# Output-weight low parts moved from the vector engine to Pool, and masks moved behind the key and value stacks, in a two-layer recurrent decoder step

## Chip, cores and metric

The kernel is one program on one core of a Trainium2 chip. The metric is the device time of one execution, in microseconds (us). PE is the matrix engine, DVE the vector engine, ACT the scalar engine, Pool the GpSimd engine and SP the engine that issues the DMA transfers. Each engine works through its own list of instructions in order, and waits on semaphores that other engines count up.

## Reference: what is computed

One step of a decoder with two layers, for a prompt group (1040 rows: 16 meta tokens and 1024 tokens) and a sample group (8 sequences of 4 tokens) that share the weights. Layer one has mLSTM matrix-memory heads beside RG-LRU channel blocks, layer two has gated linear attention (GLA) heads. The last operation of both layers is the output projection, cut down to:

```python
mix = jnp.concatenate([hm, hl], axis=-1)          # layer one: 2048 features
out = jnp.einsum('ble,ed->bld', mix, w_out)       # w_out: 2048 x 1024
y = x + _rmsnorm(out, post_g)
...
o = _head_norm(o, g_norm_g, G_HEADS) * jax.nn.silu(r)   # layer two: 2048 features
out = jnp.einsum('ble,ed->bld', o, w_out)
y = x + _rmsnorm(out, post_g)
```

The recurrences run over chunks of the sequence and carry a state from chunk to chunk; for the samples a state per sequence and head is read, used and written back.

## The kernel before, in words

Each layer has a stage that projects and one that mixes. The change touches the two mixing stages, `stage_mix_a` (tiles with the prefix ma_) and `stage_mix_c` (prefix mc_).

**Steps.** A mixing stage has 36 steps, `NSTEP = 4 * NC`: nine chunks of 128 tokens by four heads. In step n, PE runs `part_a(n + 1)` (transposes and scores of the next head), the first half of the output products of the step before, `out(n - 1, 0)`, then the work of one sample state, `unit`, then `out(n - 1, 1)`, `part_c(n)` (transposes of the normed head) and `part_b(n + 1)` (products with values, keys and state). The other engines follow in the same order of steps.

**Weights in two parts.** Every product of the output projection is made of three matmuls on fp32r numbers: high part by high part, high by low, low by high. The weights are 16 tiles of 128 x 1024. ACT rounds a tile to its high part (`split_w_hi`, L1406), and then the low part is raw minus high. It is made by DVE for the first two tiles of a group of four (`split_w_lo`, L1416, one instruction of 1024 columns for a tile) and by Pool for the other two (`split_w_lo_pool`, L1424, four instructions of 256 columns for a tile). Group 0 is made ahead of the step loop; group n + 1 is made at the end of step n, for n = 0, 1, 2. After that all weights are there, and they are used again for each chunk.

**The low part of the mix.** Pool also makes the low part of what the weights are multiplied with. In stage A `lru_lo(n)` (L2237) must be done before `out(n, 0)`, and `lo_head(n)` (L2232) before `out(n, 1)`; `next_q` (L2242, L2244) lies between the two. In stage C `lo(n)` (L3154) must be done before `out(n, 0)`. Ahead of it, Pool scales the recurrent state of the head (`scale_state`, L3147), makes `sample_head` (L3161) or a `stack_lo` (L3193) and `next_q`. In stage C, ACT's `stack_hi(1, 0)` of step 1 waits for `sample_head(1)` by Pool.

**The start of stage C.** Six stacks of sample keys and values are split, ACT the high part (`stack_hi`, L2978), Pool the low part (`stack_lo`), and turned by PE (`first_turn`, L2806). Pool makes two of them, then clears a tile and makes two masks (13 linked instructions, L3198 to L3210), then the other four, `first_q` (four short instructions) and the weights of group 0. DVE waits for all 13 (`dve.wait_ge(pool_chain, POOL_LINKS)`) ahead of the step loop; in the loop, the masks are first read in `scores(0)` and `group_keys(0)`.

Of the kernel before, what the change touches and what calls it, by code (L numbers as in the profile page):

```python
# [87 lines left out]
def linker(eng, sem, base=0):  # L88

    k = [0]  # L90

    def link(ins):
        k[0] += 1
        ins.then_inc(sem, 1)
        eng.wait_ge(sem, base + k[0])
    link.count = lambda: k[0]
    return link
# [233 lines left out]
class Projection:  # L331
# [40 lines left out]
    def products(self, pe, n, s, half, hooks):  # L372

        pe.wait_ge(self.w_lo_ready, n + 1)
        if not (isinstance(n, int) and n < 2):
            pe.wait_ge(self.psum_free[s], half)
        for k in range(KT):
            if k in hooks:
                hooks[k]()
            for j, (w, x) in enumerate(self.passes(s)):  # L380
                for t in range(3):
                    ins = pe.matmul(self.ps[:, 3 * s + t, 0:TC], w[:, k, :], x[:, k, t * TC:(t + 1) * TC],  # L382
                                    start=(k == 0 and j == 0), stop=(k == KT - 1 and j == 2))
        ins.then_inc(self.gemm_done, 1)
# [854 lines left out]
class OutProjection:  # L1239
# [54 lines left out]
    def split_w_lo(self, dve, k):  # L1294
        for j, e in enumerate(self.order[4 * k:4 * k + 4]):
            dve.wait_ge(self.w_hi_ready, 4 * k + j + 1)
            dve.tensor_tensor(self.w_lo(e), self.raw(e), self.w_hi[:, e, :].bitcast(F32), ALU.subtract
                              ).then_inc(self.w_ready, 1)
# [56 lines left out]
class OutRing:  # L1355
# [54 lines left out]
            self.split_w_hi_one(act, k, j)  # L1410

    def split_w_lo(self, dve, k):
        for j in range(2):
            e = self.order[4 * k + j]
            dve.wait_ge(self.w_hi_ready, 4 * k + j + 1)
            dve.tensor_tensor(self.w_lo(e), self.raw(e), self.w_hi[:, e, :].bitcast(F32), ALU.subtract  # L1416
                              ).then_inc(self.w_ready, 1)

    def split_w_lo_pool(self, pool, k):
        for j in range(2, 4):  # L1420
            e = self.order[4 * k + j]
            pool.wait_ge(self.w_hi_ready, 4 * k + j + 1)
            for cols in (slice(q * D // 4, (q + 1) * D // 4) for q in range(4)):
                ins = pool.tensor_tensor(self.w_lo(e)[:, cols], self.raw(e)[:, cols], self.w_hi[:, e, cols].bitcast(F32), ALU.subtract)  # L1424
            ins.then_inc(self.w_ready_pool, 1)
# [13 lines left out]
    def products(self, pe, ps, n, tiles, freed, new_w):  # L1439

        if new_w:
            at = self.order.index(tiles[0][1])
            pe.wait_ge((self.w_ready, self.w_ready_pool)[at % 4 // 2], at // 4 * 2 + 2)
        for half in range(2):
            cols = slice(half * 512, half * 512 + 512)
            if freed:
                pe.wait_ge(self.out_read, freed - 1 + half)
            for i, e in tiles:
                w_hi, w_lo, at = self.w_hi[:, e, cols], self.w_lo(e)[:, cols], 4 * (n % 2) + i
                first, last = e == self.order[0], e == self.order[-1]  # L1450
                if n < 8 * H:
                    for j, (m, w) in enumerate(((self.m_hi, w_hi), (self.m_hi, w_lo), (self.m_lo, w_hi))):
                        ins = pe.matmul(ps[:, 6 + half, :], m[:, at, :], w, start=first and j == 0, stop=last and j == 2)  # L1453
                else:
                    for j, w in enumerate((w_hi, w_lo)):
                        ins = pe.matmul(ps[0:64 + LAST, 6 + half, :], self.m_hi[:, at, 0:64 + LAST], w,  # L1456
                                        start=first and j == 0, stop=last and j == 1)
            if half == 0 and last:
                ins.then_inc(self.m_used, 1)
        return ins  # L1460
# [1120 lines left out]
def stage_mix_c(nc, S, scr_d, w_early, w_late, post_d, x_d, y_d, s0_d, out_sp, out_ss, first):  # L2581


    with ExitStack() as ctx:
# [50 lines left out]
        pool_chain = sem("mc_pool_chain")  # L2635
# [32 lines left out]
        def where(n):  # L2668

            return n // H, n % H, P if n < 8 * H else TAIL  # L2670

        def unit_of(n):

            u = n - 1
            return u if 0 <= u < UNITS else None

        def early_aux(n):

            if n == 0:
                return ("scores", 0)  # L2680
            g, j = (n - 2) // 8 + 1, (n - 2) % 8
            if n < 2 or g >= H or j == 7:
                return None
            return ("turn", g, j) if j < 6 else ("scores", g)
# [14 lines left out]
        with nc.Block() as block:  # L2699
# [334 lines left out]
            def _(dve):  # L3034
# [3 lines left out]
                def part_a(n):  # L3038
                    c, h, rows = where(n)
                    dve.wait_ge(turned, n + 1)  # L3040
                    if n:
                        dve.wait_ge(b_done, n)
                    k, x = ps[0:rows, 0, P:P + 256], ps[0:rows, 0, 0:rows]
                    dve.tensor_copy(kh[0:rows, :], k).then_inc(k_chain, 1)
                    mask = S.mask_one[0:rows, 0:rows]
                    dve.tensor_tensor(sc[0:rows, 0:rows], x, mask, ALU.mult).then_inc(sc_chain, 1)
                    dve.tensor_tensor(sh[0:rows, 0:rows], x, mask, ALU.mult).then_inc(sc_chain, 1)
                    dve.wait_ge(k_chain, n + 1)
                    dve.tensor_tensor(kl[0:rows, :], k, kh[0:rows, :].bitcast(F32), ALU.subtract)
                    dve.wait_ge(sc_chain, 2 * n + 2)  # L3050
                    dve.tensor_tensor(sl[0:rows, 0:rows], sc[0:rows, 0:rows], sh[0:rows, 0:rows].bitcast(F32), ALU.subtract
                                      ).then_inc(sc_ready, 1)
                    dve.wait_ge(v_ready, n + 1)
                    dve.tensor_tensor(vl[0:rows, :], ps[0:rows, 1, :], vh[0:rows, :].bitcast(F32), ALU.subtract).then_inc(vl_ready, 1)
# [34 lines left out]
                def scores(g):  # L3089
                    dve.wait_ge(aux_done, aux_at["scores", g] + 1)  # L3090
                    for i in range(2):
                        ins = dve.tensor_tensor(ss[g % 2][i * NS:(i + 1) * NS, 0:NS], AUX[0:NS, 0:NS], mask_s[:], ALU.mult)
                    ins.then_inc(aux_read, 1)
# [14 lines left out]
                                      ALU.mult).then_inc(mp_ready, 1)  # L3108
                part_a(0)
                O.split_w_lo(dve, 0)  # L3110
                dve.wait_ge(pool_chain, POOL_LINKS)
                for n in range(NSTEP):
                    c, h, rows = where(n)
                    u = unit_of(n)
                    add_state(n)
                    if n + 1 < NSTEP:
                        part_a(n + 1)
                    if early_aux(n) and early_aux(n)[0] == "scores":
                        scores(early_aux(n)[1])
                    if n == 0:  # L3120
                        group_keys(0)
                    if u is not None:
                        update(u)
                        if u + 1 < UNITS:
                            group_keys(u + 1)
                    if late_aux(n):
                        mix_samples(late_aux(n)[1])
                    part_m(n)
                    if h == 0 and c:
                        O.post_dve(dve, ps, c - 1)  # L3130
                    if u is not None and u % NSEQ == NSEQ - 1:
                        sum_samples(u // NSEQ)
                    if n < UNITS:
                        sample_state_lo(n)
                    if n + 1 < H:
                        O.split_w_lo(dve, n + 1)
# [4 lines left out]
            def _(pool):  # L3141
# [43 lines left out]
                def stack_lo(g, j):  # L3185

                    p = 6 * g + j
                    pool.wait_ge(stk_hi, p + 1)
                    if j < 2:
                        dst, x = stk[p % 2][:, 2 * NS:3 * NS], kg[:, j, :]  # L3190
                    else:
                        dst, x = stk[p % 2][:, NS:2 * NS], hs_in[g % 2][:, 2 + j, :]
                    pool.tensor_tensor(dst, x, stk[p % 2][:, 0:NS].bitcast(F32), ALU.subtract).then_inc(stk_ready, 1)  # L3193
                sample_head(0)
                for j in range(2):
                    stack_lo(0, j)
                link = linker(pool, pool_chain)
                link(pool.memset(qm[:].bitcast(F32), 0.0))  # L3198
                for t in range(3):
# [10 lines left out]
                link(pool.affine_select(out=part, in_=part, compare_op=ALU.is_ge, fill=0.0,  # L3210
                                        base=0, pattern=[[-SLEN, NSEQ], [0, SLEN]], channel_multiplier=1))
                assert link.count() == POOL_LINKS
                for j in range(2, 6):
                    stack_lo(0, j)
                first_q()
                O.split_w_lo_pool(pool, 0)
                for n in range(NSTEP):
# [17 lines left out]
POOL_LINKS = 13  # L3235
# [169 lines left out]
```

## Time and profile before

| | us |
|---|---|
| median of 3 runs | 2122.22 (2121.11 to 2123.66) |
| the profiled execution | 2119.16 |
| its span, first to last instruction | 2117.4 |
| stage A, recurrence and output projection | about 696 to 1085 |
| stage C, the same | about 1653 to 2117 |

The profile is of one execution. Times in it count from the first instruction of the span. A row of a timeline has the start, the length, engine, line, operation, output and inputs, and in brackets how long the engine sat idle before it and what ended that.

### The profile page before, as it was taken

The numbers are of one execution on the slowest core, as the hardware profiler recorded it, in microseconds if no ns is written. First come the engines' busy times: TensorE is split into PE (matmuls) and PEld (weight loads), VectorE is DVE, ScalarE is ACT, GpSimd is POOL, SyncE is SP. The second block draws the span as 40 slices with busy tenths as digits, with TensorE's granted clock in tenths as the row PEclk, the third lists the DMA queues.
The fourth block names the chain that finished last, engine by engine and source line by source line (L and its number), as shares of the span: only waits on it lengthen the run. The fifth ranks groups of instructions, "written<-read, shape, count | busy, mean of one in ns | idle before, by whom it ended". The sixth has DMA issues, their size and how long they took to land. (4 is left out here: it accounts for less than half of the span.)

```text
span 2117.4 us, 32898 instructions
## 1 busy us (share of the span) xinstructions
PE 2036.4 (96%) x12606; PEld 1828.8 (86%) x12606; DVE 1312.1 (62%) x2265; ACT 840.1 (40%) x1535; POOL 282.6 (13%) x430
## 2 busy tenths in 40 slices
PE   7999999999999799999969999999999799999998
PEld 7999999999999678788649999999999677777774
DVE  5466676555564776766656557676555566666664
ACT  5555543333231544444355344332211443343333
POOL 0000000000000621211100000000000552323222
PEclk9999999999999899999979999999999899999999
DMA  4111133352333654565332332444333544545442
GB/s 139 56 65 54 65 95 92 122 162 89 116 101 101 234 161 149 162 170 152 103 114 75 93 91 83 140 133 132 123 93 105 199 152 169 179 160 180 159 153 72
DMA packets 209222, 264.36 MB, mean 125 GB/s; under 512 B 48228, under 2 KB 156004, under 8 KB 207032
## 3 DMA queue, kind: packets, MB, share of 16 engines
q1 hardware_dynamic: 209080, 262.42, 39.2%
q8 instruction: 95, 1.56, 0.3%
q14 instruction: 47, 0.39, 0.1%
HBM read 172.39 MB, written 89.99 MB: 124 GB/s over the span
## 5 line engine op out<-in xcount | busy, mean ns | idle before, releaser
L568 DVE TENSOR_TENSOR pa_stage<-pa_ps,pa_stage 128x536 f32<-128x536 f32 x110 | 77.1, 713 | 122.9 <-PE pa_ps L535 110.0
L568 DVE TENSOR_TENSOR pc_stage<-pc_ps,pc_stage 128x536 f32<-128x536 f32 x110 | 77.1, 713 | 94.4 <-PE pc_ps L535 73.5
L382 PE MATMUL pa_ps<-a_XT_hi,pa_w_hi 128*128 128x358 f32 x576 | 133.2, 340 | 0.3 <-PEq L201 0.3
L382 PE MATMUL pa_ps<-a_XT_hi,pa_w_lo 128*128 128x358 f32 x576 | 125.9, 327 | 0.0
L382 PE MATMUL pa_ps<-a_XT_lo,pa_w_hi 128*128 128x358 f32 x576 | 125.8, 326 | 0.0
L535 PE MATMUL pc_ps<-c_XT_hi,pc_w_hi 128*128 128x268 f32 x384 | 110.2, 287 | 0.0
L535 PE MATMUL pa_ps<-a_XT_hi,pa_w_lo 128*128 128x268 f32 x384 | 110.1, 287 | 0.0
L535 PE MATMUL pc_ps<-c_XT_hi,pc_w_lo 128*128 128x268 f32 x384 | 110.1, 287 | 0.0
L535 PE MATMUL pc_ps<-c_XT_lo,pc_w_hi 128*128 128x268 f32 x384 | 110.1, 287 | 0.0
L535 PE MATMUL pa_ps<-a_XT_lo,pa_w_hi 128*128 128x268 f32 x384 | 110.0, 287 | 0.0
L535 PE MATMUL pa_ps<-a_XT_hi,pa_w_hi 128*128 128x268 f32 x384 | 109.8, 286 | 0.0
L1453 PE MATMUL mc_ps<-mc_wout_hi,mc_mix_hi 128*128 128x512 f32 x256 | 105.7, 413 | 1.2 <-POOL mc_mix_lo L3154 1.2
L382 PEld LDWEIGHTS pa_ps<-a_XT_hi,pa_w_hi 128*128 128x128 f32 x576 | 100.2, 189 | 5.9 <-issue 0.6
L1453 PE MATMUL ma_ps<-ma_wout_hi,ma_mix_hi 128*128 128x512 f32 x256 | 104.7, 409 | 0.1
L1453 PE MATMUL mc_ps<-mc_wout_hi,mc_mix_lo 128*128 128x512 f32 x256 | 100.8, 394 | 0.0
L1453 PE MATMUL mc_ps<-mc_wout_lo,mc_mix_hi 128*128 128x512 f32 x256 | 100.7, 393 | 0.0
L1453 PE MATMUL ma_ps<-ma_wout_hi,ma_mix_lo 128*128 128x512 f32 x256 | 100.4, 392 | 0.0
L1453 PE MATMUL ma_ps<-ma_wout_lo,ma_mix_hi 128*128 128x512 f32 x256 | 99.9, 390 | 0.0
L382 PEld LDWEIGHTS pa_ps<-a_XT_hi,pa_w_lo 128*128 128x128 f32 x576 | 99.6, 189 | 0.0
L382 PEld LDWEIGHTS pa_ps<-a_XT_lo,pa_w_hi 128*128 128x128 f32 x576 | 99.4, 189 | 0.0
L3147 POOL TENSOR_TENSOR mc_state<-mc_state,gf 128x512 f32<-128x512 f32 x72 | 74.8, 1060 | 98.2 <-DVE mc_state L3062 98.2
L382 PE MATMUL pc_ps<-c_XT_hi,pc_w_hi 128*128 128x358 f32 x384 | 84.4, 328 | 0.3 <-PEq L201 0.3
(589 smaller groups left out, 6120.2 us busy)
## 6 DMA issues: line engine op xcount, KB each, us to landing
pa_w_raw<-in_w_a SPq DMA_DIRECT2D x57, 512.0 KB, 4.6
pc_w_raw<-in_w_c SPq DMA_DIRECT2D x49, 512.0 KB, 4.8
scr_c<-pc_stage SPq DMA_DIRECT2D x48, 512.0 KB, 3.2
scr_a<-pa_stage SPq DMA_DIRECT2D x40, 512.0 KB, 3.2
mc_sample_state<-in_s SPq DMA_DIRECT2D x32, 512.0 KB, 4.6
out_s_s<-mc_sample_state SPq DMA_DIRECT2D x32, 512.0 KB, 2.7
ma_sample_state<-in_c SPq DMA_DIRECT2D x32, 257.0 KB, 4.1
out_c_s<-ma_sample_state SPq DMA_DIRECT2D x32, 257.0 KB, 3.1
```

The source lines that it names most:

```text
L382: ins = pe.matmul(self.ps[:, 3 * s + t, 0:TC], w[:, k, :], x[:, k, t * TC:(t + 1) * TC], start=(k == 0 and j == 0), stop=(k == KT - 1 and ...
L535: ins = pe.matmul(bank[:, half, :], a[:, k, :], b[:, k, cols], start=(k == 0 and j == 0), stop=(k == KH - 1 and j == 2))
L568: dve.tensor_tensor(dst, self.out(p, product), x, ALU.add).then_inc(self.added, 1)
L1453: ins = pe.matmul(ps[:, 6 + half, :], m[:, at, :], w, start=first and j == 0, stop=last and j == 2)
L3147: ins = pool.tensor_tensor(cst[:, h, d, :], cst[:, h, d, :], factor, ALU.mult)
```

## The change

Groups 1 to 3 of the output weights get their low parts from Pool alone, all four tiles; group 0 stays shared. PE's wait follows: for the first two tiles of group 0 it waits for DVE's count, for all others for Pool's. In stage C, Pool makes the four remaining stacks ahead of the cleared tile and the masks, and DVE's wait for the masks comes in step 0 behind `add_state(0)` and `part_a(1)`. Both mixing stages use `OutRing`, so both get the first part.

```diff
     def split_w_lo(self, dve, k):
-        for j in range(2):
+        for j in range(0 if k else 2):
...
     def split_w_lo_pool(self, pool, k):
-        for j in range(2, 4):
+        for j in range(0 if k else 2, 4):
...
-            pe.wait_ge((self.w_ready, self.w_ready_pool)[at % 4 // 2], at // 4 * 2 + 2)
+            if at < 2:
+                pe.wait_ge(self.w_ready, 2)
+            else:
+                pe.wait_ge(self.w_ready_pool, at)
...
                 O.split_w_lo(dve, 0)
-                dve.wait_ge(pool_chain, POOL_LINKS)
                 for n in range(NSTEP):
...
                         part_a(n + 1)
+                    if n == 0:
+                        dve.wait_ge(pool_chain, POOL_LINKS)
...
                     stack_lo(0, j)
+                for j in range(2, 6):
+                    stack_lo(0, j)
                 link = linker(pool, pool_chain)
...
                 assert link.count() == POOL_LINKS
-                for j in range(2, 6):
-                    stack_lo(0, j)
                 first_q()
```

## Rows read from the trace of the kernel before

**Rows 1.** The page: busy time, share of the span, instructions of each engine.

```profile
PE 2036.4 (96%) x12606; PEld 1828.8 (86%) x12606; DVE 1312.1 (62%) x2265; ACT 840.1 (40%) x1535; POOL 282.6 (13%) x430
```

**Rows 2.** Stretch, length, busy us (count) of PE, PEld, DVE, ACT, Pool; PE clock, DMA share, GB/s.

```profile
757.84:850.00 92.16, 90.48 (x479) 74.17 (x480) 66.03 (x192) 39.44 (x122) 16.68 (x35) 1.00 0.54 160
...
1728.00:1850.00 122.00, 121.99 (x574) 91.37 (x573) 76.22 (x146) 46.84 (x112) 38.37 (x58) 1.00 0.51 172
```

**Rows 3.** PE's timeline, stage A.

```profile
744.37 0.41 PE L1835 MATMUL ma_ps<-ident,ma_normed 128*128 128x128 f32 x2 [1.87 <-DVE ma_sample_state L2069]
...
747.81 0.48 PE L1453 MATMUL ma_ps<-ma_wout_hi,ma_mix_hi 128*128 128x512 f32 x1
```

**Rows 4.** PE's timeline, stage C.

```profile
1662.14 0.31 PE L2806 MATMUL mc_ps<-ident,mc_stack 128*96 128x128 f32 x1 [2.05 <-POOL mc_stack L3193]
...
1675.17 0.48 PE L1453 MATMUL mc_ps<-mc_wout_hi,mc_mix_hi 128*128 128x512 f32 x1
...
1693.89 0.31 PE L2883 MATMUL mc_ps<-ident,mc_stack 128*96 128x128 f32 x1 [0.89 <-DVE mc_scores_lo L3051]
...
1716.15 0.47 PE L1453 MATMUL mc_ps<-mc_wout_hi,mc_mix_hi 128*128 128x512 f32 x1
```

**Rows 5.** The tile wout_lo: durations in ns, min/median/max, and starts.

```profile
L1424 POOL TENSOR_TENSOR ma_wout_lo<-wout_a_early,ma_wout_hi x16: 721/740/1023, 703.1 to 720.5; 128x256 fp32r<-128x256 f32 x16
...
L1416 DVE TENSOR_TENSOR ma_wout_lo<-wout_a_early,ma_wout_hi x4: 1223/1226/1230, 699.9 to 714.3; 128x1024 fp32r<-128x1024 f32 x4
...
L1424 POOL TENSOR_TENSOR mc_wout_lo<-wout_c_early,mc_wout_hi x16: 719/729/1722, 1665.4 to 1682.3; 128x256 fp32r<-128x256 f32 x16
```

**Rows 6.** The same view for L1424 alone: stretch, length, Pool busy, clock, DMA.

```profile
1676.10:1683.00 6.90, 6.88 (x8) 1.00 0.35 134
...
715.00:721.30 6.30, 6.19 (x8) 1.00 1.00 400
```

**Rows 7.** ACT's timeline, stage A, the high parts of group 1.

```profile
712.08 3.88 ACT L1406 ACTIVATE ma_wout_hi<-wout_a_early 128x1024 fp32r<-128x1024 f32 x4
```

**Rows 8.** Pool's timeline, stage A, steps 0 and 1.

```profile
711.73 0.72 POOL L2232 TENSOR_TENSOR ma_mix_lo<-ma_mix_plain,ma_mix_hi 128x256 fp32r<-128x256 f32 x1 [2.02 <-ACT ma_mix_hi L1973]
715.09 6.19 POOL L1424 TENSOR_TENSOR ma_wout_lo<-wout_a_early,ma_wout_hi 128x256 fp32r<-128x256 f32 x8 [2.64 <-ACT ma_wout_hi L1406]
721.24 0.78 POOL L2237 TENSOR_TENSOR ma_mix_lo<-ma_hl,ma_mix_hi 128x256 fp32r<-128x256 f32 x1
...
722.30 0.21 POOL L2244 TENSOR_TENSOR ma_q_masked<-ma_sample_in,ma_q_masked 128x8 fp32r<-128x8 f32 x1
```

**Rows 9.** Pool's timeline, stage C, from the cleared tile to step 1.

```profile
1656.11 1.00 POOL L3198 MEMSET mc_q_masked<- 128x1088 f32 x1
...
1658.47 1.19 POOL L3204 TENSOR_SCALAR_AFFINE_SELECT mc_mask_keys<-mc_mask_keys 32x8 f32<-32x8 f32 x1
...
1660.79 0.18 POOL L3204 TENSOR_SCALAR_AFFINE_SELECT mc_mask_keys<-mc_mask_keys 32x8 f32<-32x8 f32 x1
...
1661.84 0.46 POOL L3193 TENSOR_TENSOR mc_stack<-first_head_c,mc_stack 128x32 fp32r<-128x32 f32 x2
...
1664.44 0.21 POOL L3166 CAST mc_q_masked<-first_head_c 128x32 fp32r<-128x32 f32 x1
...
1665.42 5.61 POOL L1424 TENSOR_TENSOR mc_wout_lo<-wout_c_early,mc_wout_hi 128x256 fp32r<-128x256 f32 x8
1670.99 2.03 POOL L3147 TENSOR_TENSOR mc_state<-mc_state,gf 128x512 f32<-128x512 f32 x2
1672.99 1.28 POOL L3154 TENSOR_TENSOR mc_mix_lo<-mc_mix_plain,mc_mix_hi 128x512 fp32r<-128x512 f32 x1
...
1685.04 0.30 POOL L3161 TENSOR_TENSOR mc_k_decayed<-mc_sample_in,gf 128x64 f32<-128x64 f32 x1
...
1686.40 1.27 POOL L3154 TENSOR_TENSOR mc_mix_lo<-mc_mix_plain,mc_mix_hi 128x512 fp32r<-128x512 f32 x1
```

**Rows 10.** Busy time by stretch, stage C, as in the rows 2.

```profile
1693.99:1697.37 3.38, 3.38 (x10) 2.60 (x11) 2.02 (x4) 0.42 (x2) 3.38 (x5) 0.53 0.23 95
```

## The prediction

> **What bounds the kernel now.** I read the page first: PE is busy for 96% of the span, Pool for 13% [rows 1]. Taken as averages, that says Pool has room for anything, and it is the wrong figure for this change, which acts only in the first four steps of the two mixing stages. So next come the stretches behind those steps. There PE is busy 90.48 of 92.16 us in stage A and 121.99 of 122.00 us in stage C, at full clock [rows 2]: PE is the bound, Pool is busy 18% and 31%, and whatever delay PE carries out of the first steps stays to the end, since nothing idle is left to absorb more than a few us in A and nothing at all in C.
>
> Then PE's timeline of the first steps. In stage A, PE waits 1.87 us ahead of `part_c` at 744.37 for DVE's update of a sample state, and there is one more such row a step earlier [rows 3]. In the steps 2 and 3 of stage A the bound is DVE's list, with its two low parts at 1.226 us each in it [rows 5]. That is what the first edit removes. In stage C, PE waits 2.05 us for the third stack, which Pool makes only behind the masks [rows 4, 9]; the second edit removes that.
>
> Last, Pool's timeline in the same steps. In stage A, eight pieces take 6.19 us, `lru_lo` 0.78, `next_q` ends at 722.51, and `lo_head` comes behind it [rows 8]. Pool then waits for ACT's high parts, 2.64 us in the row shown, because its first tile is the third of the group. So Pool has a little slack in a step of about 11.4 us (PE's `part_c` at 744.37, the one before 11.37 earlier), and no more than that.
>
> **The change part by part.**
>
> DVE: six times two instructions of 1.22 us leave (groups 1 to 3, both stages), 2.4 us of a step. What that can give in stage A is PE's wait for DVE, 2 x 1.87 = 3.7 us [rows 3], a small rest in step 1 on top; behind it PE's own work is the limit. In stage C it gives nothing of its own as long as PE waits for Pool, which comes next.
>
> Pool: six times eight more pieces. A piece is 0.740 us at the median in A and 0.729 in C, with single ones up to 1.02 and 1.72 [rows 5]; the long ones fall into DVE's big subtractions, two of which leave each step. Eight pieces without such a block took 5.61 us [rows 9], with one 6.88 and 6.19 [rows 6]. Sixteen: 11.2 without, 13.8 at the worst row twice. I take 12.1: 16 x 0.73 = 11.7, and 0.4 for the DVE instructions that stay (the low part of the sample state above all).
>
> Stage A. Pool can start on the group with the first high part and not the third: ACT begins at 712.08 and makes four in 3.88 [rows 7], so the first is ready near 713.15; Pool is free from 712.45 [rows 8]. Pieces to 725.25. `lru_lo(1)` 0.75, `next_q` 0.55 and `lo_head(1)` 0.75 follow: 727.3. Group 2 follows at once, since ACT is ahead: to 739.4, the three to 741.45; group 3 to 753.55, `lru_lo(3)` to 754.3. Pool's step is thus 12.1 + 2.05 = 14.15 us, against 11.37 now and PE's own 9.7. Who is queued behind the pieces: `lru_lo(n)`, for which PE's `out(n, 0)` waits. PE reaches it early in steps 2, 3 and 4 and waits (about 1.7, then 4 to 5 us each). `out(3, 0)` began at 747.81 [rows 3]; it will begin at 754.3: **+6.5**. Both of DVE's 1.87 are inside that wait and bring nothing. Also behind `lru_lo(3)` is SP, whose next load of the recurrence's rows waits for it, and with it the loads for head 6; PE wants those only a step later, so I cost them at nothing, 0 to 1 us if that cover is gone. From step 4 on Pool has no pieces and is ahead again.
>
> Stage C, start. The stacks come ahead of the masks, so PE's 2.05 us go, and the next head's `part_a` starts about 1.9 earlier, near 1662.9. The last stack is ready near 1662.6, not 1664.5. But the masks now stand ahead of `first_q` and the pieces. They took 5.7 us, from 1656.11 to 1661.84 [rows 9], of which two instructions (one of 1.19 shown, another of 1.06) were blocked where like ones take 0.18; so 3.8 to 5.7, and I take 4.0, with DVE mostly idle beside them. 1662.6 + 4.0 + `first_q` 1.0 (1664.44 to 1665.42): group 0 starts at 1667.6 and not 1665.42. DVE's wait for the masks, moved behind `part_a(1)`, is reached near 1667.5 and ends near 1666.6, at 1668.3 by the long bound; only `scores(0)`, `group_keys(0)` and the mix of step 0 are queued behind it, and they have 3 us before Pool asks for the mix. That edit is free under that cover and would cost up to 0.8 without.
>
> Then 5.6 for group 0, 2.03 `scale_state`, 1.28 `lo(0)` [rows 9]: 1676.5. PE's `out(0, 0)` began at 1675.17 [rows 4], so PE, 1.9 earlier at the place, now waits there some 3 us: +1.4 already. Group 1: 12.1, to 1688.6; `scale_state(1)` 2.05, to 1690.7; from `sample_head` to the end of `lo(1)` it was 1685.04 to 1687.67, 2.63 [rows 9] (ACT's stack is queued behind `sample_head`, its high part of the mix behind that, and the high parts of group 2 behind that again, ready near 1693.9): `lo(1)` ends at 1693.3. Group 2 from 1693.9 to 1706.0, then 2.05, a stack and `next_q` 0.7, `lo(2)` 1.3: 1710.0. Group 3 to 1722.1, 2.05, 0.7, 1.3: `lo(3)` ends at 1726.2. `out(3, 0)` began at 1716.15 [rows 4]: **+10.1**. PE waits some 5 us in each of steps 2, 3 and 4. The start's 1.9 us are in the PE wait.
>
> The clock. In stage C, behind waits of which the last is the 0.89 at 1693.89 [rows 4], PE's granted clock is 0.53, which is near the lower of its levels, 1.2 and not 2.4 GHz, over 3.38 us of dense work [rows 10]: 3.38 x 0.47 = 1.6 us lost. After waits of 4 to 5 us I expect that each time. In the middle steps it is lost under Pool's cover (PE has 4 to 5 us there); behind the last wait of each stage it counts: **+3.2** for both, 0 if the clock stays up, 5 if the low stretches run half again as long.
>
> Sum: 6.5 + 10.1 + 3.2 = 19.8 us, by the profiled execution's own time 2119.16 to 2139.0. That execution is 3.06 below the median of the runs; by the median, 2142.0. I say 2141.5.
>
> **Bounds.** Six groups at 11.2 take 5.4 off, at 13.8 put 10.2 on; all of this is on Pool's chain. Clock 0 to 5. Masks at 5.7 put 1.7 on. Taken each at its end that is 2133.5 to 2156; with a half of the block at most, since most DVE work in these steps is short, 2150.
>
> **Rivals.**
> Faster: Pool's extra pieces stay hidden, and DVE's relief shows. For it: Pool's 13% [rows 1], and Pool starts 2 us earlier in a group. It would give 3.7 in A and 1.9 to 3 in C, about 2116. It decides at Pool's step: hidden if four tiles plus 2.05 fit into PE's 9.7 us, a tile under 1.9 us; four pieces take 2.9 [rows 5]. Against it stand 64 recorded pieces. Chance 4%.
>
> No change: a tile on Pool at about twice DVE's price, 2 x 1.22 = 2.44 us; then a group takes 9.8 and not 12.1, six of them 13.8 less, the stalls in A are short and the clock stays up: 16.6 - 13.8 = 2.8, near 2125. Against it: the same rows, 2.4 times and not 2. Chance 3%. The Trainium skill, GPSIMD Engine Reference, section Engine selection, states this price, GpSimd about two times slower than VectorE for elementwise work with two inputs; the trace here shows 4 x 0.740 = 2.96 against 1.226, so the row decides.
>
> Slower by less: PE's delay in A is partly won back in A's 1.7 us of idle per 92 [rows 2], the clock stays up, pieces unblocked: 2127 to 2133.5. Chance 9%.
>
> Slower by more: DVE, no longer held by PE, runs its two-input work into every group, and pieces stretch as in the 6.88 row [rows 6]; above 2150. Chance 10%. The same reference, section Specifications, says that GpSimd's interfaces to SBUF are shared with VectorE and contended by DVE instructions with two SBUF inputs; the 1.72 us piece beside DVE's big subtraction agrees [rows 5].
>
> **How the numbers follow.** Forecast (Pool bound in both stages, 2133.5 to 2150) 74%; the range 2133 to 2150 leaves out some 13% on the slower side split to both ends and the 7% of the other signs. A difference of 0.2%, 4.2 us, is about what a measurement of this kernel can tell from no change. Faster 0.04; same 0.03 and a little of the third rival, 0.04; slower 0.92.
>
> **What the profile after would show.** Right: sixteen pieces in a row of 11.5 to 12.5 us on Pool, six times; PE idle 4 to 5 us ahead of L1453 in steps 3 and 4 of stage A, released by Pool's `ma_mix_lo` or the issue behind it, and some 5 us in stage C, released by L3154; no PE wait for L2069 in those steps; PE's clock near 0.5 for some 3 us behind these waits; `out(3, 0)` near 754.3 in A and about 8 + 10 us later than now in C. DVE's wait for the masks short. Wrong: Pool's pieces faster than 0.7 us, PE's wait still for DVE, or the delay of a stage gone by its end.

## The result, and the profile after

The changed kernel takes 2137.6 us at the median (2135.7 to 2139.7) against 2122.0 us in the same comparison: a ratio of 1.0074, with a 95% interval of 1.0062 to 1.0085. It is 15.6 us slower; forecast were 2141.5 us, in a range of 2133 to 2150. Its profiled execution took 2136.86 us, 17.7 more than that of before, at a mean granted clock of 0.977 and not 0.982.

The page of the kernel after, busy time by engine:

```profile
PE 2043.8 (96%) x12606; PEld 1835.3 (86%) x12606; DVE 1303.5 (61%) x2253; ACT 840.3 (39%) x1535; POOL 314.4 (15%) x478
```

Beside [rows 1], DVE has 12 instructions less and Pool 48 more; Pool's share went from 13% to 15%. From this line nobody would expect 15 us.

The tile of the low parts in the kernel after (durations in ns, min/median/max, then starts), which answers to [rows 5]:

```profile
L1424 POOL TENSOR_TENSOR ma_wout_lo<-wout_a_late,ma_wout_hi x32: 721/732/1182, 726.6 to 751.5; 128x256 fp32r<-128x256 f32 x32
...
L1424 POOL TENSOR_TENSOR mc_wout_lo<-wout_c_early,mc_wout_hi x32: 720/732/1722, 1673.8 to 1705.2; 128x256 fp32r<-128x256 f32 x32
```

A piece costs what it did. So the price per piece is not in question, only where the pieces stand. Pool's timeline in stage A (start, length, what, and in brackets the idle time before it and its releaser), against [rows 8]:

```profile
712.95 11.46 POOL L1424 TENSOR_TENSOR ma_wout_lo<-wout_a_early,ma_wout_hi 128x256 fp32r<-128x256 f32 x16 [0.74 <-ACT ma_wout_hi L1406]
724.37 1.19 POOL L2240 TENSOR_TENSOR ma_mix_lo<-ma_hl,ma_mix_hi 128x256 fp32r<-128x256 f32 x1
...
726.62 12.19 POOL L1424 TENSOR_TENSOR ma_wout_lo<-wout_a_late,ma_wout_hi 128x256 fp32r<-128x256 f32 x16
738.78 0.79 POOL L2240 TENSOR_TENSOR ma_mix_lo<-ma_hl,ma_mix_hi 128x256 fp32r<-128x256 f32 x1
...
740.64 11.56 POOL L1424 TENSOR_TENSOR ma_wout_lo<-wout_a_late,ma_wout_hi 128x256 fp32r<-128x256 f32 x16
752.16 0.72 POOL L2240 TENSOR_TENSOR ma_mix_lo<-ma_hl,ma_mix_hi 128x256 fp32r<-128x256 f32 x1
```

Only ahead of the first group does Pool idle. From there to 752.88 it never stops, and each group is followed by the one instruction, `lru_lo(n)`, for which PE waits. PE's timeline in stage A shows the other side:

```profile
725.61 0.50 PE L1456 MATMUL ma_ps<-ma_wout_hi,ma_mix_hi 128*128 128x512 f32 x1 [0.28 <-POOL ma_mix_lo L2240]
...
739.63 0.79 PE L1456 MATMUL ma_ps<-ma_wout_hi,ma_mix_hi 128*128 128x512 f32 x1 [4.46 <-POOL ma_mix_lo L2240]
...
752.94 0.50 PE L1456 MATMUL ma_ps<-ma_wout_hi,ma_mix_hi 128*128 128x512 f32 x1 [1.29 <-POOL ma_mix_lo L2240]
```

PE's first multiplication of `out(3, 0)` started at 747.81 [rows 3] and starts at 752.94 here: 5.13 us late. PE's waits for DVE's sample state, 4.0 us in the kernel before, are gone in these steps, as the change intends, and 6.0 us of waits for Pool stand in their place.

In stage C PE's timeline reads:

```profile
1659.13 0.66 PE L2795 MATMUL mc_ps<-ident,first_head_c 128*128 128x128 f32 x2 [2.21 <-PEq L2351]
...
1669.08 0.31 PE L2809 MATMUL mc_ps<-ident,mc_stack 128*96 128x128 f32 x1 [0.62 <-POOL mc_stack L3197]
...
1683.67 0.80 PE L1456 MATMUL mc_ps<-mc_wout_hi,mc_mix_hi 128*128 128x512 f32 x1 [6.70 <-POOL mc_mix_lo L3158]
...
1699.35 0.50 PE L1456 MATMUL mc_ps<-mc_wout_hi,mc_mix_hi 128*128 128x512 f32 x1 [2.17 <-POOL mc_mix_lo L3158]
...
1716.39 0.50 PE L1456 MATMUL mc_ps<-mc_wout_hi,mc_mix_hi 128*128 128x512 f32 x1 [4.60 <-POOL mc_mix_lo L3158]
...
1732.27 0.50 PE L1456 MATMUL mc_ps<-mc_wout_hi,mc_mix_hi 128*128 128x512 f32 x1 [0.90 <-POOL mc_mix_lo L3158]
```

The stage's first instruction (the first line) was at 1652.95 in the kernel before:

```profile
1652.95 0.41 PE L2792 MATMUL mc_ps<-ident,first_head_c 128*128 128x128 f32 x2 [2.21 <-PEq L2348]
```

The wait for a stack, 2.05 us [rows 4], is now 0.62, and four waits for Pool's low part of the mix follow, 14.4 us together. `out(3, 0)` was at 1716.15 [rows 4] and is at 1732.27: 16.12 late, of which 6.18 came with the stage's start, so stage C adds 9.94.

Is this lag carried to the end? The kernel before, DVE's timeline, its read of PE's result of the mix in the step after `out(3, 0)` of stage A, in a late step of that stage, in the step after `out(3, 0)` of stage C, and in one of the last steps:

```profile
754.54 0.49 DVE L2095 TENSOR_TENSOR ma_mix_plain<-ma_ps,first_head_a 128x128 f32<-128x128 f32 x2 [1.78 <-PE ma_ps L1835]
...
1024.27 0.49 DVE L2095 TENSOR_TENSOR ma_mix_plain<-ma_ps,first_head_a 128x128 f32<-128x128 f32 x2 [1.41 <-PE ma_ps L1835]
...
1723.88 0.69 DVE L3107 TENSOR_TENSOR mc_mix_plain<-mc_ps,mc_rin 128x512 f32<-128x512 f32 x1 [1.62 <-PE mc_ps L2835]
...
2062.61 0.69 DVE L3107 TENSOR_TENSOR mc_mix_plain<-mc_ps,mc_rin 128x512 f32<-128x512 f32 x1 [1.53 <-PE mc_ps L2835]
```

The same four in the kernel after:

```profile
759.72 0.49 DVE L2098 TENSOR_TENSOR ma_mix_plain<-ma_ps,first_head_a 128x128 f32<-128x128 f32 x2 [1.77 <-PE ma_ps L1838]
...
1029.47 0.49 DVE L2098 TENSOR_TENSOR ma_mix_plain<-ma_ps,first_head_a 128x128 f32<-128x128 f32 x2 [1.41 <-PE ma_ps L1838]
...
1740.00 0.69 DVE L3110 TENSOR_TENSOR mc_mix_plain<-mc_ps,mc_rin 128x512 f32<-128x512 f32 x1 [1.62 <-PE mc_ps L2838]
...
2078.66 0.69 DVE L3110 TENSOR_TENSOR mc_mix_plain<-mc_ps,mc_rin 128x512 f32<-128x512 f32 x1 [1.53 <-PE mc_ps L2838]
```

The lag is 5.18, 5.20, 16.12 and 16.05 us. Nothing of either delay is won back in its stage, since PE is full or nearly so there [rows 2]. The account of the profiled executions: stage A 5.2, 1.0 between A's first steps and C's start, stage C 9.9, and 1.6 behind C's last steps, 17.7 together. The 1.0 and the 1.6 lie in code that the change does not touch.

For the 1.6 the trace shows a cause. Near the end of stage C, PE's clock falls in the kernel after, and at the same place of the kernel before it does not (windows as in the rows 2, before and then after):

```profile
2100.00:2104.00 4.00, 3.25 (x17) 2.23 (x15) 0.58 (x2) 1.32 (x4) 2.05 (x3) 1.00 0.18 71
```

```profile
2116.00:2120.00 4.00, 4.00 (x13) 2.83 (x12) 0.46 (x1) 1.06 (x3) 2.04 (x2) 0.57 0.15 59
```

4 us at 0.57 lose 4 x 0.43 = 1.7 us. No wait for Pool brings this on: in the 31 us ahead of it PE was busy for 30.72. It also differs between executions of one kernel. The kernel with the masks between the stacks (below) was profiled twice, and its end, counted from the same late step, took 54.9 us in one profile and 56.3, with such a low stretch, in the other, against 54.8 before and 56.4 after. What makes the clock fall there in one execution and not in another is open, and the 1.0 was not traced. The medians differ by 15.6 and the profiled executions by 17.7, because the one of the kernel before ran 2.8 us below its median and the one after 0.7 below.

### The profile page after: what moved, and what is told of

It is laid out like the page before. It is cut to its first block and busy times, and to the rows that moved or that the text cites. A ratio compares the mean times of both kernels' runs of the same rounds, so it can differ in the third digit from the quotient of the medians.

```text
span 2135.1 us, 32933 instructions
## 1 busy us (share of the span) xinstructions
PE 2043.8 (96%) x12606; PEld 1835.3 (86%) x12606; DVE 1303.5 (61%) x2253; ACT 840.3 (39%) x1535; POOL 314.4 (15%) x478
## 5 line engine op out<-in xcount | busy, mean ns | idle before, releaser
L1456 PE MATMUL mc_ps<-mc_wout_hi,mc_mix_hi 128*128 128x512 f32 x256 | 107.3, 419 | 14.4 <-POOL mc_mix_lo L3158 14.4
```

## The experiments

"Stage A" and "stage C" below are the growth of this lag within the stage's first steps, read in the profile of each kernel: in stage C from its first instruction, as above, in stage A from PE's first wait for the normed head, since stage A does not begin at the same time in every execution. That wait ended at these times, before and then after:

```profile
707.13 0.44 PE L1835 MATMUL ma_ps<-ident,ma_normed 128*128 128x128 f32 x2 [2.30 <-DVE ma_normed L2086]
```

```profile
706.89 0.69 PE L1838 MATMUL ma_ps<-ident,ma_normed 128*128 128x128 f32 x2 [2.69 <-DVE ma_normed L2089]
```

By this measure the changed kernel has stage A +5.4 and stage C +9.9. Differences of medians are against the kernel before in the same comparison. The changed lines stand in short form.

**Only the masks moved.**

```
   part_a(0); O.split_w_lo(dve, 0)
-  dve.wait_ge(pool_chain, POOL_LINKS)        # now behind part_a(1)
...
+  for j in range(2, 6): stack_lo(0, j)       # ahead of the masks
```

> The kernel before with only the second edit: in stage C Pool makes all six stacks ahead of the masks, and DVE's wait for the masks comes behind part_a(1); the low parts stay shared two and two. Theory (Pool's queue is what counts, and moving the masks only puts them ahead of group 0): the stage's first PE wait goes, but group 0 starts some 2.2 us later in the stage and out(0, 0) waits for lo(0); of the +9.9 us that stage C gained in the changed kernel, this edit is 1 to 2.5 us, so a total of +1 to +2.5 us. Rival one (the mask edit is a gain of its own, hidden only by the pieces): -1 to -2 us. Rival two (the mask edit makes half of stage C's loss): +4 us or more.

Measured: 2125.1 against 2122.0, ratio 1.0012 (1.0002 to 1.0022), +3.1; stage C +2.8. That is more than the 1 to 2.5 expected, and less than rival two. PE's and Pool's timelines of this kernel, one line of each:

```profile
1680.12 0.79 PE L1453 MATMUL mc_ps<-mc_wout_hi,mc_mix_hi 128*128 128x512 f32 x1 [8.73 <-POOL mc_mix_lo L3155]
```

```profile
1668.24 8.52 POOL L1424 TENSOR_TENSOR mc_wout_lo<-wout_c_early,mc_wout_hi 128x256 fp32r<-128x256 f32 x8
```

The group starts 1.2 us later in the stage (13.66 us into it and not 12.47), and so it moves into DVE's two-input subtractions of step 0, the last of them the two tiles of group 1. Eight pieces take 8.52 us where they took 5.61 [rows 9]. The edit for itself is a small loss.

**Only the low parts, in both stages, and in stage A alone.** The first is the changed kernel without the masks' edit; the second asks for the layer in the same line:

```
-        for j in range(2):          # DVE
+        for j in range(0 if k and self.layer == 0 else 2):
-        for j in range(2, 4):       # Pool
+        for j in range(0 if k and self.layer == 0 else 2, 4):
```

> The kernel before with the first edit alone in both stages; masks and DVE's wait where they were. Theory: what is left of the changed kernel's +15.6 us when the masks' share of 1 to 2.5 is taken away: +13 to +15 us. Rival (the two edits overlap, since PE waits for Pool either way): as much as the changed kernel, +15.5 us or more, and then the masks edit alone would be near 0.

Measured: 2136.6 against 2122.0, 1.0065 (1.0048 to 1.0081), +14.6; stage A +5.5, stage C +8.65.

> The kernel before with the first edit in stage A alone: groups 1 to 3 all made by Pool there, stage C as it was. Theory: out(3, 0) of stage A starts 5 us later than before, and this is carried unchanged: +5 to +6 us in all. Rival (the delay of stage A is won back in its idle time or at the change of stage, and stage C makes it all): 0 to +2 us. In the profile: pieces in rows of 16 lasting 11.4 to 12.2 us, PE waits for L2240's counterpart of 4 us or more in one step, none for the sample state's update in these steps.

Measured: 2126.4 against 2122.0, 1.0023 (1.0012 to 1.0034), +4.35; stage A +5.45, and another 0.95 up to stage C's start. Stage C, whose code is that of before, came out 1.0 longer. So the low parts make 14 to 15 of the 15.6 us, in the proportion of the forecast (A less than C), and the masks about one on top of them, though 3.1 alone. And code that is unchanged moves: between the first steps of stage A and the start of stage C every other profile takes 0.5 to 3.7 us more than the one of the kernel before, and the kernel that was profiled twice (masks between the stacks, below) took 1.6 more in one profile and 3.0 in the other. Terms of that size can't be read from one execution.

**Only the relief of DVE.** The low parts of the first two tiles of groups 1 to 3 are not made at all, and PE multiplies by the high part in their place; this is the part of the computation that is left out, and PE's work is of the same length.

```
-        for j in range(2):
+        for j in range(0 if k else 2):
...
+                if place >= 4 and place % 4 < 2: w_lo = w_hi
```

> DVE is relieved and Pool is not loaded: for the first two tiles of groups 1 to 3 no low part is made by anyone, and PE multiplies with the high part in its place (so the same number of matmuls runs, and these two tiles' low parts are left out of the result). Everything else as before. Theory (the forecast's account of what DVE's relief is worth when Pool has room): PE's two waits of 1.87 us for DVE in stage A go, and a small one, -3.5 to -4.5 us there; in stage C PE's waits for DVE of 0.5 to 0.9 us in steps 2 and 3 go, -1 to -3 us; together -5 to -7 us. Rival (the relief is worth nothing even so, since another wait takes its place at once): 0 to -1.5 us.

Measured: 2112.8 against 2122.0, 0.9958 (0.9941 to 0.9974), −9.2; stage A −4.5, stage C −4.5, more than the 5 to 7 us expected. The relief is real, and in stage A a little larger than the 4.0 us that PE waited there for DVE, of which [rows 3] show one; what of it comes by way of Pool's pieces, no longer held by DVE, was not separated.

**Pool's load alone.** In stage A, DVE keeps its tiles and Pool makes eight more subtractions of the same shape per group, into a spare tile:

```
+            for part in range(2 if k and self.layer == 0 else 0):
...
+                    ins = pool.tensor_tensor(self.spare[...], w, w, ALU.subtract)
```

> Pool's load alone, in stage A: the kernel before, but for each of Pool's two tiles in groups 1 to 3 of stage A, Pool also makes four more subtractions of 256 columns into a spare tile that nothing reads. DVE still makes its two tiles, so Pool has sixteen pieces in a group as in the changed kernel and DVE has no relief. Theory (Pool's queue sets the first steps; DVE's relief is inside PE's wait): the loss of stage A is at least that of the first edit in stage A alone (+4.4 us), and some 2 to 4 us more, because Pool starts group 1 only with the third high part and its pieces lie beside DVE's big subtractions: +6 to +10 us. Rival (the loss in stage A comes from the relieved DVE's new order and not from Pool's load): under +4 us.

Measured: 2131.5 against 2121.9, 1.0047 (1.0031 to 1.0062), +9.6; stage A +9.7. Its chain of waits, the sum by releaser (total, times, longest), and its PE timeline:

```profile
PE ma_ps L1464 <- POOL ma_mix_lo L2248: 10.5, 3, 5.5
```

```profile
744.16 0.80 PE L1464 MATMUL ma_ps<-ma_wout_hi,ma_mix_hi 128*128 128x512 f32 x1 [5.51 <-POOL ma_mix_lo L2248]
```

Load without relief costs 9.7 in stage A, relief without load gives 4.5, and both at once should cost 5.2 if they add: the changed kernel's stage A shows 5.4. That Pool's load is what costs is shown by this. That the two add up so well is in part luck, for the relief works in two ways. Alone it takes away PE's waits for DVE. Beside the load PE waits for Pool and not for DVE, and the relief works on Pool's chain: in this run Pool starts group 1 at 714.89, in the changed kernel at 712.95, and its first two groups take 12.5 and 13.3 us beside DVE's pairs where they take 11.5 and 12.2 there.

Two limits. The added pieces have one tile for both inputs, and four of them took about 2.6 us where four real ones take 2.9, so the load is a little light. And the profiled execution was 15.5 us longer than the one before, with 3.1 us between stage A's first steps and stage C's start and 1.3 in stage C, which the edit does not touch; the medians, +9.6, do not show them.

**One tile to Pool instead of two.** DVE one, Pool three, in both stages, without the masks' edit:

```
+    def nd(self, k): return 1 if k else 2    # tiles of DVE
```

> A dose in between: DVE makes one tile of each of the groups 1 to 3, Pool three, in both stages; masks as before. Theory: in stage A Pool's step is 12 pieces and 2.05 us, 10.9 us, against 11.4 now and 14.1 in the changed kernel, and DVE's is one tile shorter, so the stage gets faster by 1 to 2 us; in stage C Pool's chain stays within 1 us of what PE needs, 0 to +1.5 us; together -2 to +0.5 us, far from half of +14.6. Rival (the loss goes with the number of pieces that move): +5 to +8 us.

Measured: 2127.5 against 2121.6, 1.0023 (1.0013 to 1.0032), +5.9; the first theory fell. Stage A +0.3, stage C +4.2. PE's timeline:

```profile
736.16 0.50 PE L1460 MATMUL ma_ps<-ma_wout_hi,ma_mix_hi 128*128 128x512 f32 x1 [2.12 <-POOL ma_mix_lo L2244]
...
1693.06 0.50 PE L1460 MATMUL mc_ps<-mc_wout_hi,mc_mix_hi 128*128 128x512 f32 x1 [3.81 <-POOL mc_mix_lo L3161]
...
1709.49 0.50 PE L1460 MATMUL mc_ps<-mc_wout_hi,mc_mix_hi 128*128 128x512 f32 x1 [3.92 <-POOL mc_mix_lo L3161]
```

And Pool's, for the instruction behind the twelve pieces:

```profile
734.40 1.70 POOL L2244 TENSOR_TENSOR ma_mix_lo<-ma_hl,ma_mix_hi 128x256 fp32r<-128x256 f32 x1
```

Already three tiles make PE wait for Pool, and where a Pool instruction meets one of DVE's subtractions it takes 1.70 us and not 0.78 [rows 8]. The split of two and two stands at the edge.

**Masks between the stacks.** With two and two, the third and fourth stack come first, then the cleared tile and most masks, the fifth stack, the last mask, the sixth:

```
+                for j in range(2, 4): stack_lo(0, j)
...
+                    if t == 2: stack_lo(0, 4)
...
+                stack_lo(0, 5)
```

> The kernel before with another order at the start of stage C: Pool makes the stacks 2 and 3, then the cleared tile and the key masks, stack 4, the sample mask, stack 5; DVE's wait for the masks lies behind part_a(1) as in the change; low parts two and two. The masks then fill the 0.9, 2.4 and 1.1 us in which Pool waited for ACT between the stacks when all stacks came first. Theory: PE's wait for the third stack goes and group 0 starts earlier than before, so lo(0) is not late: -1 to -3 us. Rival (any order that puts masks behind stacks costs, since the weights of group 0 come later): 0 to +3 us, as with the masks edit alone.

Measured: 2118.8 against 2121.6, 0.9989 (0.9979 to 0.9998), −2.8; stage C −4.0. A second comparison of the same kernel:

> The interleaved kernel once more, in five rounds, since its first interval ended at -0.2 to -4.4 us: theory -2 to -3 us and an interval clear of zero; rival, the gain was chance, within 1 us of the kernel before.

Measured: 2120.4 against 2121.9, 0.9994 (0.9985 to 1.0003), −1.5; stage C −1.6. The sign is the same, but the second interval holds 1. The profile of the second has a wait that the first had not in this length, in its sum of waits by releaser:

```profile
PE mc_ps L1453 <- POOL mc_mix_lo L3155: 4.0, 1, 4.0
```

So it is not settled that this version beats the kernel before; if it does, by some 1 to 3 us.

**The same with one tile more for Pool in stage A only.**

> The two together where each pays: the interleaved start of stage C, and in stage A alone one tile on DVE and three on Pool. Theory: -1 to -2 us of stage A and -1 to -3 of stage C add up, as the stages lie behind each other: -2.5 to -5 us. Rival: the stage A part gives nothing, since Pool takes DVE's place in PE's wait: as the interleaved kernel alone.

Measured: 2120.35 against 2121.6, 0.9996 (0.9985 to 1.0006), −1.3; stage A +0.6, stage C −1.4. The first theory missed here too: in stage A the third tile gives nothing.

**The changed kernel with the masks between the stacks.**

> The changed kernel with the masks interleaved between the stacks at the start of stage C, as in the interleaved kernel, in place of behind all six. Theory: as Pool's chain sets stage C from group 0 to lo(3), and the masks' 3.8 us leave it nearly whole, the loss falls by 3 to 4 us: +11 to +13 us against the kernel before. Rival (PE's own chain is the limit again as soon as the masks leave, so little is won): +14 us or more.

Measured: 2133.9 against 2121.9, 1.0059 (1.0044 to 1.0074), +12.0; stage A +5.4, stage C +6.3. The masks' place is worth 3.6 us by both medians and by stage C, and the loss of the low parts stays.

**The changed kernel with each group's second half a step later.** Pool makes two tiles ahead of `lru_lo(n)` and the two others behind it, since PE needs them only later:

```
+                    if 0 < n < H: O.split_w_lo_pool(pool, n, 1)
...
+                        O.split_w_lo_pool(pool, n + 1, 0)
```

> The changed kernel with the same pieces in another place of Pool's list: at the end of step n Pool makes only the first two tiles of group n + 1; the other two come in step n + 1, in stage A between lru_lo(n + 1) and next_q, in stage C behind lo(n + 1). PE needs these two only for the second half of the products. The load per step is the same, but what PE waits for first stands ahead of half of it. Theory (the pieces cost because lru_lo and lo are queued behind them): PE's wait shrinks by what it can now do ahead of it, the first half of the products and a unit, 3 to 4 us in a stage at the last step: +7 to +11 us in all against the kernel before, in place of +15.6. Rival (it is Pool's total load, whatever its order): +14 us or more.

Measured: 2135.2 against 2121.9, 1.0059 (1.0041 to 1.0077), +13.3, between the two and nearer the rival (+14 or more) than the theory (+7 to +11); stage A +5.2, stage C +9.8. PE's timeline in its stage A:

```profile
740.89 0.50 PE L1456 MATMUL ma_ps<-ma_wout_hi,ma_mix_hi 128*128 128x512 f32 x1 [3.30 <-POOL ma_mix_lo L2235]
```

The waits change their place and PE's delay in the stages stays what it was. What costs is how much Pool has to do in these steps, and hardly in which order these pieces stand.

## Why the forecast held, and where it missed

**Pool becomes the bound: shown.** Groups of sixteen took 11.46, 12.19 and 11.56 us in stage A and 11.14 and 11.09 in stage C where they stand in one line, against 12.1 taken; the sixth, in two rows, took 11.7. All but one are a little cheaper. The runs with load alone and with relief alone show the mechanism from both sides. The rule of the Trainium skill, GPSIMD Engine Reference, section Engine selection, about two times slower than VectorE for two inputs, was the rival "no change"; four pieces of 0.732 us against 1.226 are 2.4 times, the trace disagrees, and its 2125 us were not seen.

**Stage A +6.5: measured 5.13 (5.4 by the measure of the experiments).** The step of Pool, forecast as 14.15 us, was 14.0 and 13.3 us from one wait's end on PE to the next (739.63 less 725.61, 752.94 less 739.63). Of the 1.37 us less, 1.1 are the groups (0.64 and 0.54 cheaper, one 0.09 dearer). "1.7, then 4 to 5 us each" was wrong for PE's waits: 0.28, 4.46 and 1.29. The delay is the same whatever the waits are, since it follows Pool's chain; their sizes depend on how long PE's own work takes between them, and that is where the clock comes in. The working had DVE's two 1.87 us "bring nothing" here. As waits of PE they do, but the run with the load alone has `out(3, 0)` 4.4 us later than the changed kernel, so the relief brings that much beside the load. The sum was near all the same, because it was added up along Pool's chain, where the earlier start and the unblocked pieces were counted.

**Stage C +10.1: measured 9.94.** Near, with parts that differ. Group 0 started 14.66 us into the stage where it had started 12.47 (1665.42 in [rows 9], 1652.95 the stage's start), 2.2 later as forecast; masks and cleared tile took 3.78, forecast 4.0. But its eight pieces took 6.56 and not 5.61, beside DVE's subtractions, and `out(0, 0)` came 2.3 later in the stage and not 1.4. Pool's timeline, the cleared tile, the last mask and group 0, then the other groups:

```profile
1668.96 1.00 POOL L3204 MEMSET mc_q_masked<- 128x1088 f32 x1
...
1672.48 0.26 POOL L3216 TENSOR_SCALAR_AFFINE_SELECT mc_mask_samples<-mc_mask_samples 32x32 f32<-32x32 f32 x1
...
1673.79 6.56 POOL L1424 TENSOR_TENSOR mc_wout_lo<-wout_c_early,mc_wout_hi 128x256 fp32r<-128x256 f32 x8
...
1683.58 11.14 POOL L1424 TENSOR_TENSOR mc_wout_lo<-wout_c_early,mc_wout_hi 128x256 fp32r<-128x256 f32 x16
...
1699.81 6.08 POOL L1424 TENSOR_TENSOR mc_wout_lo<-wout_c_early,mc_wout_hi 128x256 fp32r<-128x256 f32 x8 [0.52 <-ACT mc_wout_hi L1406]
1705.86 5.66 POOL L1424 TENSOR_TENSOR mc_wout_lo<-wout_c_late,mc_wout_hi 128x256 fp32r<-128x256 f32 x8
...
1716.30 11.09 POOL L1424 TENSOR_TENSOR mc_wout_lo<-wout_c_late,mc_wout_hi 128x256 fp32r<-128x256 f32 x16
```

So `lo(0)` came about 1.0 us later in the stage than forecast. From its end to that of `lo(3)` it took 48.6 us and not 49.7: the three groups were 2.4 cheaper together, and most of the rest went to one `scale_state` of 3.02 us (at 1711.47) and to a wait of 0.81 for ACT ahead of `lo(3)`. The misses cancel, and that 9.94 lies so near 10.1 is luck. PE's waits of "some 5 us" were 6.70, 2.17, 4.60 and 0.90.

**The clock +3.2: the step that failed.** Forecast was that behind the last wait of each stage PE would run some 3.4 us of dense work at the lower clock, with nothing to hide it. Windows of the kernel after, each from the start of `out` behind a wait, and last one of the kernel with one tile moved (stretch, length, busy us of PE, PEld, DVE, ACT, Pool; PE clock, DMA share, GB/s):

```profile
739.63:744.04 4.41, 4.41 (x10) 3.46 (x11) 0.00 (x0) 0.26 (x1) 4.33 (x8) 0.50 0.00 0
752.94:756.50 3.56, 3.56 (x18) 3.00 (x19) 2.40 (x7) 1.95 (x7) 1.21 (x3) 1.00 0.72 238
```

```profile
1683.67:1689.70 6.03, 6.03 (x14) 4.48 (x15) 0.00 (x0) 0.00 (x0) 6.03 (x9) 0.51 0.00 0
1699.35:1703.00 3.65, 3.65 (x10) 2.82 (x11) 3.65 (x8) 3.65 (x6) 3.19 (x4) 0.56 0.48 149
1716.39:1720.10 3.71, 3.71 (x10) 2.88 (x11) 0.69 (x1) 0.70 (x2) 3.71 (x6) 0.57 0.00 0
1732.27:1735.80 3.53, 3.53 (x15) 2.71 (x16) 3.53 (x9) 1.79 (x6) 1.23 (x2) 1.00 0.77 294
```

```profile
1709.49:1713.00 3.51, 3.51 (x11) 2.72 (x12) 1.53 (x5) 1.32 (x3) 3.51 (x6) 0.67 0.00 1
```

Behind the waits of 4.46, 6.70, 2.17 and 4.60 us the granted clock is 0.50 to 0.57, at or near 1.2 GHz, and PE gets about half its work done (10 matmuls in 4.41 us, where 15 to 18 fit in 3.5 at 1.00). By length and clock of each window that is 2.2, 3.0, 1.6 and 1.6 us. But in those middle steps Pool sets the pace, so the slow clock makes PE's step longer and its next wait shorter: the last waits are 1.29 and 0.90 us, and behind them the clock stays at 1.00. In stage A this can be added up: Pool's step of 13.3 us, less 9.7 of PE's own work as the working had it, less 2.2 for the clock, leaves 1.4, and 1.29 was measured. The term is 0 and not 3.2, as the working had it for "if the clock stays up". It had taken the last wait for 4 to 5 us, like the others, and forgotten that the clock of the step before eats it up.

The term itself is real where the last wait is long. With one tile moved, the last wait of stage C was 3.92 us, and behind it the clock was 0.67 over 3.51 us, 1.2 us that nothing hid (the last of the windows). The length of the wait alone does not tell what follows: behind 0.90 us the clock stayed at 1.00 here, and behind 0.89 it was 0.53 in the kernel before [rows 4, 10]. The low stretch at the end of stage C, 1.6 us, was not in the forecast at all.

**The masks "free" on DVE, and SP's load: held.** DVE's timeline around the moved wait:

```profile
1672.35 0.69 DVE L3057 TENSOR_TENSOR mc_v_lo<-mc_ps,mc_v_hi 128x512 fp32r<-128x512 f32 x1 [0.47 <-ACT mc_v_hi L2933]
1672.96 0.36 DVE L3095 TENSOR_TENSOR mc_sample_scores<-mc_ps,mc_mask_samples 32x32 f32<-32x32 f32 x2
```

No idle time stands ahead of the instruction that needs the masks. In PE's sum of waits no transfer is named, as none was before. ACT waits once for such a load, 0.85 us at 756.55, and the lag behind it stays at 5.2 us, so the loads behind `lru_lo(3)` cost PE nothing.

**What DVE's relief gives: undersized.** The working said 3.7 us in A and in C nothing of its own; the run with the relief alone gave 4.5 and 4.5. In the changed kernel it does not appear as PE's waits for DVE, but as Pool's earlier start and shorter pieces, as said of stage A.

**Sum.** Without the clock, 16.6 were forecast. Stages A and C gave 5.1 and 9.9, 15.1 together, and the medians 15.6. So the forecast's 19.8 was too high by about the clock's 3.2 and the 1.4 of stage A. Of the 2.6 us in untouched code in the profiled execution's 17.7, 1.6 are the low clock at the end of stage C, and the 1.0 stays open.

## What to carry to other kernels

Whether an engine has room is asked of the steps in which the work lands, not of its share of the span: Pool was at 13% and had about 3 us in a step of 11.4, where eight pieces more need 6. Where a second engine is bound next to the first, price a move by two runs, the load alone and the relief alone; here their sum came within 0.2 us of the whole, but by two different ways of the relief, so the third run, of both, is still needed. And a slow stretch of PE's clock behind a wait costs nothing while another engine sets the pace, so it is to be counted behind the last wait only, and from a row that shows the clock there.

## What was not expected of the hardware

Pool's two-input subtractions and DVE's hold each other up. A Pool piece of 0.73 us took 1.72 in the worst case, eight pieces 5.61 to 8.52, and DVE's pair of 1024 columns, 2 x 1.226 us when alone [rows 5], took 3.42 beside Pool in the kernel with only the masks moved and 4.26 in the one with three tiles for Pool in stage A, in DVE's timelines:

```profile
1672.08 3.42 DVE L1416 TENSOR_TENSOR mc_wout_lo<-wout_c_early,mc_wout_hi 128x1024 fp32r<-128x1024 f32 x2
```

```profile
1672.03 4.26 DVE L1419 TENSOR_TENSOR mc_wout_lo<-wout_c_early,mc_wout_hi 128x1024 fp32r<-128x1024 f32 x2
```

The Trainium skill, GPSIMD Engine Reference, section Specifications, has the interfaces to SBUF shared by the two and contended by DVE instructions with two SBUF inputs; these rows agree. It makes the start of a group matter beyond the time by which it is moved: in the run of the masks alone the group started 1.2 us later in the stage and took 2.9 us longer, and the stage's first steps ended 2.8 us later.
